# Fourteen gate tiles move into the scan of the first mixer, whose products go on four quarters of the array

**Trace summary.** How to read it: one execution, slowest core, us unless ns; L and a number is a source line. 1 busy time by engine, 2 the same in 40 slices (tenths; PEclk the granted TensorE clock), 3 DMA queues, 4 the chain that set the end, 5 groups by cost and what they waited for, 6 DMA issues and landing times. The chain is left out here.

```text
span 3751.3 us, 80899 instructions
## 1 busy us (share of the span) xinstructions
PE 3210.4 (86%) x33564; PEld 2675.7 (71%) x33564; DVE 1609.8 (43%) x2654; ACT 944.7 (25%) x1831; POOL 572.1 (15%) x615
## 2 busy tenths in 40 slices
PE   8999999888897979999999568888969995988873
PEld 6878777788775768999999457777859773544431
DVE  3155654334335633111989436665544424111113
ACT  2022311122132212100554234444421110211111
POOL 1000000000001000000323044445410001222222
PEclk9999999999998998999999679999979997999997
DMA  4335455321136333332554321111035238999997
GB/s 126 93 119 195 165 202 190 101 54 45 57 129 229 108 105 96 94 96 93 176 173 145 102 79 46 53 53 42 26 110 167 73 88 341 418 419 417 413 412 296
DMA packets 314850, 595.26 MB, mean 159 GB/s; under 512 B 56993, under 2 KB 221706, under 8 KB 285590
## 3 DMA queue, kind: packets, MB, share of 16 engines
q1 hardware_dynamic: 263348, 455.68, 34.3%
q10 hardware_dynamic: 40329, 118.90, 9.0%
q0 software_dynamic: 10928, 17.08, 1.3%
HBM read 472.36 MB, written 139.97 MB: 163 GB/s over the span
## 5 line engine op out<-in xcount | busy, mean ns | idle before, releaser
L3304 PE MATMUL ex_bank_ps<-ex_w_gate_up_sb,ex_xT_sb 128*64 128x256 f32 x2240 | 282.9, 407 | 87.9 <-DMA ex_w_gate_up_sb<-in_w_up_e 82.1
L3304 PEld LDWEIGHTS ex_bank_ps<-ex_w_gate_up_sb,ex_xT_sb 128*64 128x64 f32 x2240 | 166.0, 141 | 216.9 <-issue 125.7
L260 DVE CAST in_w_hi_sb<-in_w_sb 128x1024 fp32r<-128x1024 f32 x119 | 81.9, 688 | 549.4 <-PE in2n_bank_ps L272 268.1
L272 PE MATMUL in2n_bank_ps<-in_h_hi_sb,in_w_hi_sb 128*128 128x352 f32 (+3 forms) x696 | 224.8, 323 | 2.1 <-DVE in_h_lo_sb L401 2.1
L272 PE MATMUL in2n_bank_ps<-in_h_lo_sb,in_w_hi_sb 128*128 128x352 f32 (+3 forms) x696 | 224.2, 322 | 0.0
L272 PE MATMUL in2n_bank_ps<-in_h_hi_sb,in_w_lo_sb 128*128 128x352 f32 (+3 forms) x696 | 223.7, 321 | 0.0
L1474 PE MATMUL mix_bank_ps<-mix_y_hi_sb,mix_wb_hi_sb 128*128 128x512 f32 (+2 forms) x480 | 170.7, 356 | 56.5 <-DVE mix_y_lo_sb L1705 44.8
L3495 DVE TENSOR_TENSOR ex_hidden_sb<-ex_silu_g_sb,ex_bank_ps 128x128 f32<-128x128 f32 x70 | 20.1, 287 | 443.7 <-ACT ex_silu_g_sb L3356 443.7
L1635 POOL TENSOR_TENSOR mix_y_lo_sb<-mix_raw_sb,mix_y_hi_sb 128x1024 fp32r<-128x1024 f32 (+1 forms) x8 | 20.0, 2498 | 1152.1 <-ACT mix_y_hi_sb L1561 1152.1
L272 PE MATMUL qkv_tile_bank_ps<-in_h_hi_sb,in_w_hi_sb 128*128 128x352 f32 (+1 forms) x576 | 186.0, 323 | 8.8 <-DVE qkv_ones_r_sb L1867 7.9
L272 PE MATMUL qkv_tile_bank_ps<-in_h_lo_sb,in_w_hi_sb 128*128 128x352 f32 (+1 forms) x576 | 185.4, 322 | 0.0
(11 more groups left out here) (480 smaller groups left out, 8166.7 us busy)
## 6 DMA issues: line engine op xcount, KB each, us to landing
ex_w_gate_up_sb<-in_w_gate_e SPq DMA_DIRECT2D x70, 1024.0 KB, 19.9
ex_w_gate_up_sb<-in_w_up_e SPq DMA_DIRECT2D x70, 1024.0 KB, 29.8
ex_w_down_sb<-in_w_down_e SPq DMA_DIRECT2D x70, 1024.0 KB, 29.6
in_w_sb<-in_w_in SPq DMA_DIRECT2D x118, 512.0 KB
scr_pT<-in_o_sb ACTq DMA_DIRECT2D x65, 512.0 KB
scr_p2T<-in_o_sb ACTq DMA_DIRECT2D x52, 520.0 KB
qkv_x_sb<-scr_p2T SPq DMA_DIRECT2D x8, 1560.0 KB, 8.1
mix_gate_sb<-scr_pT SPq DMA_DIRECT2D x24, 512.0 KB, 3.5
```

The lines of the kernel that those rows point to most:

```text
L260: dve.tensor_copy(self.w_hi[:, s, :, 0:width], w).then_inc(self.w_hi_rdy, 1)
L272: last = pe.matmul(self.psum(s, n)[:width, 0:m], w_[:, s, k, 0:width], h_[:, k, a:a + m], start=(k == 0 and z == 0), stop=(k == KT - 1 and ...
L3304: last = t.matmul(bank[m * BT:(m + 1) * BT, GU_B + b % 2, 0:2 * P], xT[:, s, k, at:at + BT], wgu[:, ws, :, k, m::M], start=(k == 0), stop= ...
```

**Timings so far.**

- time, median of 3 runs: 3744.97 us (3739.28 to 3747.4)
- the profiled execution's own time: 3753.08 us
- its span: 3751.3 us
- TensorE busy, share of the span: 3210.4 us, 86%
- VectorE, ScalarE, GpSimd busy: 1609.8, 944.7, 572.1 us
- granted TensorE clock, mean: 0.938
- instructions: 80899

**Task.**

```python
SEQ, D_MODEL, N_HEADS_A, HEAD_A = 1024, 1024, 8, 64
N_GATE_IN = 3 * D_MODEL            # the gate columns of w_in: 24 tiles of 128

def _rwkv7_step(state, inp):
    r_t, w_t, k_t, v_t, a_t, b_t = inp
    sa = jnp.einsum('bhvk,bhk->bhv', state, a_t)
    state = (state * w_t[:, :, None, :] + sa[..., None] * b_t[:, :, None, :]
             + v_t[..., None] * k_t[:, :, None, :])
    y_t = jnp.einsum('bhvk,bhk->bhv', state, r_t)
    return state, y_t
...
y = (y - mean) * lax.rsqrt(var + GN_EPS)      # per head, then gain, bias, bonus, silu(z)
```

**Patch.** The 24 gate tiles are divided anew: four beside the convolution, four beside the pooling, fourteen in the scan (one in each of the chunks 0 to 13), two beside the normalisation. In the scan, the four pairs of heads are split in two: each product of one pair of pairs keeps its halves ("straight"), that of the other crosses from the lower to the upper partitions and back, into another bank, so that the two use all four quarters; `gv` and `U` stay on two. The identity is added to a power ahead of its product by GpSimd for the crossed pairs. Between nine groups of the chain TensorE does slices of the gate tile, of three matmuls each, two slices as a rule; VectorE splits the next tile's weight in three parts between rounds; ScalarE stores the two pieces apart. The other three stages have their loops over tiles rearranged, and the normalisation takes its four blocks in two pairs, with the same functions of ScalarE side by side.

```diff
+    def split_in_parts(self, dve, i, u):
+        ...
+        yield dve.tensor_copy(hi, w).then_inc(self.w_hi_rdy, 1)
+        dve.wait_ge(self.w_hi_rdy, self.number(i, u) + 1)
+        yield dve.tensor_tensor(lo[:, 0:KT // 2, :], w[:, 0:KT // 2, :], hi[:, 0:KT // 2, :].bitcast(F32), ALU.subtract)
+        yield dve.tensor_tensor(lo[:, KT // 2:, :], w[:, KT // 2:, :], hi[:, KT // 2:, :].bitcast(F32), ALU.subtract).then_inc(self.w_split, 1)
+
+    def slices(self, pe, i, u, first_done, first_free):
+        s = self.place(u)
+        pe.wait_ge(self.w_split, self.number(i, u) + 3)
+        if u:
+            pe.wait_ge(first_free, u)
+        for n, (a, m) in enumerate(self.pcs):
+            if n:
+                pe.wait_ge(self.evac, self.number(i, u) + 2)
+            for k in range(KT):
+                for z, (w_, h_) in enumerate(((self.w_hi, self.h_hi), (self.w_hi, self.h_lo), (self.w_lo, self.h_hi))):
+                    last = pe.matmul(self.psum(s, n)[:, 0:m], w_[:, s, k, :], h_[:, k, a:a + m],
+                                     start=(k == 0 and z == 0), stop=(k == KT - 1 and z == 2))
+                if k == KT - 1:
+                    last.then_inc(self.mm_done if n else first_done, 1)
+                yield
...
 def rwkv_scan(...)
+        order = [("gb",), ("nT",), ("tok",), ("gk",), ("NT", 1), ("v",), ("NT", 2), ("gv",), ("P", 1)]
+        for r in rounds[2:]:
+            order += [("NT", r), ("P", r - 1)]
+        order += [("P", ROUNDS)]
...
+            def product(b, at, pitch, p, i, o, *operands, w=None):
+                x, a = (0, p) if i(p, half[0]) == o(p, half[0]) and p >= HERE else (p // HERE, p % HERE)
+                for n, (lhsT, rhs_) in enumerate(operands):
+                    for h in half:
+                        out = bank[o(p, h), b + x, at + a * pitch:at + a * pitch + (w or pitch)]
+                        last = t.matmul(out, lhsT(i(p, h), p), rhs_(i(p, h), p), start=(n == 0), stop=(n == len(operands) - 1))
+                    yield last
...
+            def products(b, at, w, i, o, *operands):
+                for p in range(HERE):
+                    straight, last = together(*[product(b, at, w, m, i, o, *operands) for m in (p, p + HERE)])
+                return straight, last
...
+            for c in range(RCH):
+                slices = tiles.slices(t, 0, c, first_done, first_free) if c < tiles.per else iter(())
+                more = iter(order if c + 1 < RCH else ())
...
+                upto("gb")
+                recur(c, "U")
+                fill(2)
+                upto("nT")
+                recur(c, "dS")
+                fill(2)
+                upto("gk")
+                recur(c, "Y")
+                fill(2)
+                upto("v")
+                fill(2)
+                upto("gv")
+                fill(1)
+                upto("P", 1)
+                fill(1)
+                for r in rounds[1:-1]:
+                    upto("P", r)
+                    fill(2)
+                if c + 1 < RCH:
+                    recur(c + 1, "rhs")
+                upto("P", ROUNDS)
+                fill(16)
...
+        @block.gpsimd
+        def _(g):
+            ...
+                    go.step(g.tensor_tensor(nti[:, r % 2, :, :], nn[:, r % 2, pairs[1], 1, :],
+                                            masks[:, EYE, :].unsqueeze(1).broadcast_to([P, HERE, RC]), ALU.add), "NT", r)
...
-        conv_branch(nc, pT, t["conv_taps_cols"], ybT, beside(GATE_AT, GATE_AT + a_third))
-        pool_branch(nc, pT, t["pool_w"][0], t["pool_scale_cols"], c["inv_cnt"], ycT, beside(GATE_AT + a_third, GATE_AT + 2 * a_third))
-        rwkv_scan(nc, ar_d, bk_d, v_d, wc_d, c["chunk_masks"], yT_d)
-        rwkv_finish(nc, yT_d, bonus_d, sz_d, t["gn_w_cols"], t["gn_b_cols"], c["blockmean"], c["gn_eps"], yaT, beside(GATE_AT + 2 * a_third, N_IN))
+        conv_branch(nc, pT, t["conv_taps_cols"], ybT, some(4))
+        pool_branch(nc, pT, t["pool_w"][0], t["pool_scale_cols"], c["inv_cnt"], ycT, some(4))
+        rwkv_scan(nc, ar_d, bk_d, v_d, wc_d, c["chunk_masks"], yT_d, some(14))
+        rwkv_finish(nc, yT_d, bonus_d, sz_d, t["gn_w_cols"], t["gn_b_cols"], c["blockmean"], c["gn_eps"], yaT, some(2))
```

More of the change, by code:

```diff
@@ L278, in store, with share @@
+    def share(self, j, turns):
+        return range(self.per * j // turns, self.per * (j + 1) // turns)
     def store(self, act, i, u, width=P, func=ACT.Copy):
@@ L457, in _ @@
         def _(sp):
[L458 to L465, removed]
+            sp.dma_start(taps[:, :, :], conv_w.rearrange("(j p) w -> p j w", p=P)).then_inc(tp, 16)
@@ L467, in _ @@
+            for j in range(CT):
+                if j >= 2:
+                    sp.wait_ge(out_rdy, j - 1)
+                sp.dma_start(inp[:, j % 2, :, :], src[j * P:(j + 1) * P, :, :]).then_inc(ld[j % 2], 16)
+                for u in tiles.share(j, CT):
+                    tiles.load(sp, 0, u + 1)
         @block.tensor
         def _(pe):
-            with pe.Fori(0, CT) as j:
-                for u in range(tiles.per):
-                    tiles.product(pe, j, u)
+            for u in range(tiles.per):
+                tiles.product(pe, 0, u)
@@ L473, in _ @@
         @block.scalar
         def _(act):
-            act.sem_inc(stored, 16)
-            with act.Fori(0, CT) as j:
-                act.wait_ge(ld, j * 16 + 16)
-                act.wait_ge(out_rdy, j + 1)
[L479 to L485, removed]
@@ L486, in _, with gate, put @@
-            act.wait_ge(stored, 16 * (CT + 1))
+            def gate(j):
+                act.wait_ge(ld[j % 2], 16 * (j // 2) + 16)
+                if j >= 2:
+                    act.wait_ge(out_rdy, j - 1)
+                act.activation(sz[:, j % 2, :], inp[:, j % 2, 3, :], ACT.Silu).then_inc(silu, 1)
+            def put(j):
+                act.wait_ge(out_rdy, j + 1)
+                act.dma_start(ybT[j * P:(j + 1) * P, :], o[:, j % 2, :]).then_inc(stored[j % 2], 16)
+            gate(0)
@@ L488, in _ @@
+            gate(1)
+            for j in range(CT):
+                put(j)
+                if j + 2 < CT:
+                    gate(j + 2)
+                for u in tiles.share(j, CT):
+                    tiles.store(act, 0, u)
+            for q in stored:
+                act.wait_ge(q, 16 * (CT // 2))
         @block.vector
         def _(dve):
-            dve.sem_inc(out_rdy, 1)
             dve.memset(cu[:, 0:pad], 0.0).then_inc(step, 1)
             dve.wait_ge(step, 1)
[L493 to L496, removed]
+            dve.wait_ge(tp, 16)
@@ L497, in _ @@
+            for j in range(CT):
+                s = j % 2
+                dve.wait_ge(ld[s], 16 * (j // 2) + 16)
                 c = Steps(dve, step, j * 5 + 1)
-                c.then(dve.tensor_tensor(cu[:, pad:pad + SEQ], inp[:, 1, :], inp[:, 2, :], ALU.mult))
-                c.then(dve.tensor_scalar(y[:, 0, :], cu[:, 0:SEQ], taps_j[:, 0:1], None, ALU.mult))
+                c.then(dve.tensor_tensor(cu[:, pad:pad + SEQ], inp[:, s, 1, :], inp[:, s, 2, :], ALU.mult))
+                c.then(dve.tensor_scalar(y[:, 0, :], cu[:, 0:SEQ], taps[:, j, 0:1], None, ALU.mult))
@@ L504, in _ @@
                 assert c.n == 5
                 dve.wait_ge(silu, j + 1)
[L506 to L509, removed]
+                if j >= 2:
+                    dve.wait_ge(stored[s], 16 * (j // 2))
+                dve.tensor_tensor(o[:, s, :], y[:, W % 2, :], sz[:, s, :], ALU.mult).then_inc(out_rdy, 1)
@@ L512, in pool_branch @@
+                for u in tiles.share(j, CT):
+                    tiles.split(dve, 0, u + 1)
 def pool_branch(nc, pT, pool_w, pool_scale, inv_cnt_d, ycT, tiles):
@@ L545, in _ @@
             zp = pT[POOL_AT + C_BR:POOL_AT + 2 * C_BR, :].rearrange("(g p) t -> p g t", p=P)
-            for n in range(tiles.per):
-                tiles.load(sp, 0, n + 1)
+            tiles.load(sp, 0, 1)
             sp.dma_start(u[:, :, pad:], up).then_inc(ld, 16)
@@ L553, in _ @@
                 sp.dma_start(inv[:, g, :], inv_cnt_d[g:g + 1, :].broadcast_to([P, SEQ])).then_inc(ld, 16)
-            for g in range(1, G):
-                for n in range(tiles.per):
-                    tiles.load(sp, g, n + 1)
+            for n in range(1, tiles.per):
+                tiles.load(sp, 0, n + 1)
             for g in range(G):
@@ L566, in _ @@
                 act.activation(sz[:, g, :], z[:, g, :], ACT.Silu).then_inc(silu, 1)
-            for g in range(G):
-                for n in range(tiles.per):
-                    tiles.store(act, g, n)
+            for n in range(tiles.per):
+                tiles.store(act, 0, n)
         @block.vector
@@ L586, in _ @@
             for g, win in enumerate(POOL_WINDOWS):
-                for n in range(1, tiles.per):
-                    tiles.split(dve, g, n)
                 if g == 0:
+                    tiles.split(dve, 0, 1)
                     dve.wait_ge(ld, 16 * n_ld)
@@ L597, in _ @@
                 dve.wait_ge(pooled_rdy, g + 1)
```

(234 more changed lines are left out.)

374 lines of the change are left out of this document (205 added, 169 removed).

**Forecast.** TensorE was taken to bound all four stages from convolution to normalisation. The three branch stages save 141 us and the scan takes 60 more, so 81 us are saved: 3664 us, range 3620 to 3708.

**Outcome.** Run time went down by 1.6%.

The changed kernel takes 3685.37 us, median of four runs, beside 3743.22 us before; three of the four are 3681.21, 3682.69 and 3688.05 us, and the fourth (4167.64 us, at a granted clock of 0.723 on the whole run) is left out of the comparison. The ratio of those three (3684 us in the mean) is 0.9842, with a 95% interval of 0.9822 to 0.9861: some 59 us less. It is faster, inside the range that was forecast, but by 59 us and not by 81.

What follows compares the result with a forecast made beforehand.

Steps and rivals of the forecast that it cites:

- The forecast's own case for a slower kernel: Scan: if quarters don't overlap beside tiles, a chunk costs 29 us, the scan 446, the kernel about 3762; slower had chance 0.04.
- The sum: All four stages: convolution, pooling and normalisation save 141 us together, the scan takes 60 more, so 81 us saved.
- The scan: Scan stage: fourteen chunks of 22 us, two without a tile at 15, first preparation 10; about 348 us, 60 more than 288.
- The part of the quarters: Scan chain: products on four quarters start 15 ns apart instead of about 31, falling to about 8 us a chunk.
- The 3 us: Scan chunk with a tile: estimated 3 us for changes of array shape and waits that two triples don't cover.
- The convolution: Convolution stage: gives up four gate tiles, some 44 us less a little for first loads and boundaries; 42 us saved.
- The pooling: Pooling stage: gives up four gate tiles of 11.1 us each; 44 us saved.
- TensorE bounds all four stages: Convolution branch to end of group normalisation: TensorE is busy 96, 98, 249 and 104 us of 107, 108, 288 and 122.
- The normalisation: Normalisation stage: gives up six tiles, 67 us, but then hangs on its VectorE and ScalarE chain; 55 us counted.
- The tiles only fill the waits: Scan: the 81 us saved come mostly from the four quarters; the moved gate tiles only fill waits, 22 us a chunk against 15.

**Why the prediction was right, and where it missed.**

The kernel became faster by 59 us, and the main cause is that the scan's products run on four quarters of TensorE's array instead of two. With the same kernel held to two quarters, all else alike, it took 3770 us, 0.66% more than the kernel before the change: the four quarters are worth 84 us, more than the whole gain. The forecast's own case for a slower kernel, quarters that don't overlap, was 3762 us with 29 us a chunk; the run gave 28.3 us a chunk.

The move of the fourteen tiles by itself came out about even, by an estimate from the same traces. A chunk of the scan takes 22.3 us with a tile and 13.8 without, so the tiles cost the scan 14 times 8.5, some 119 us, and the three stages that gave them up became 119 us shorter (40.8, 32.4 and 46.0). Without tiles the scan would be some 57 us shorter than before, which is nearly the whole gain. Held to two quarters a tile costs a chunk 12.1 us (28.3 against 16.2), so beside the tiles the four quarters are worth the 84 us and not only the 57. The estimate rests on the one chunk without a tile beside the next one's preparation; no run has four quarters with the tiles left where they were.

- **The sum, right in part by offset.** The forecast had the stages give up 141 us and a tile cost the scan 7 us (22 us a chunk against 15), 98 us in all: 43 us were to come from the move and 38 from the shorter scan. The move brought about nothing and the shorter scan about 57. That the total stayed in the range is in part luck, as the two errors go opposite ways.
- **The scan, right.** It was said that a chunk with a tile would take 22 us, made of 8 us of products on four quarters, 11.1 of the tile and 3 of changes and uncovered waits. It takes 22.3, and the scan is 62.5 us longer where 60 were forecast. The part of the quarters was worked out from the second mixer's matmuls, 15 ns from one to the next; held to two quarters a chunk takes 28.3 us, 6.0 more. The 3 us were only estimated, and no trace before the change shows them; with the 8 they make 11, and 11.2 us are left beside the tile. The timeline of the changed kernel gives most of the 3, by an estimate from one pair of changes: going to the wide matmuls of a slice and back costs some 0.3 us (the last narrow pair to the first wide matmul takes 0.15 us instead of 0.06, the first wide one 0.34 to the next instead of 0.23, and 0.09 us more pass on the way back), and nine such changes make 2.6 us. The Trainium skill, page "TensorEngine Tiling (Array Packing)", section "Key Properties", says that a change of tiling mode drains TensorE; the trace agrees, with these 0.3 us a pair. A chunk without a tile was put at 15 us and takes 13.8. The whole scan was put at 348 us and takes 355.5; the difference of 62.5 is close to 60 also because the scan before was taken as 288 us and was 293.0.
- **The convolution, right.** Four tiles of 11.1 us less were counted as 42 us; the stage is 40.8 us shorter.
- **The pooling, wrong by 12 us.** The step that failed is "TensorE bounds all four stages", carried over to a stage that had lost half of its tiles: 44 us were counted and 32.4 came. The stage's inputs land 22 us after its start, before and after; TensorE then had one tile of 11 us to do where it had had two, and idled 13.2 us until the first pooled product. When two tiles were put ahead of that product, the stage went from 73.5 us to 67.5. What is left, about 6 of the 12 us, goes by the trace of that run to VectorE's chain behind the landing: TensorE waited 5.0 us for VectorE to split the next tile's weight, and VectorE was busy 10.6 of the 10.9 us from the landing to the end of that wait. No run shortens that chain, so this part is read from the trace and not shown by a change.
- **The normalisation, wrong by 9 us.** It was said that the chain of VectorE and ScalarE would hold the stage, and 55 us were counted; 46 came. TensorE no longer holds it, being busy 43 of 75 us, but neither does the work of the other two, 25 and 20 us: the second pair of blocks waits for inputs whose transfers start only when the first pair gives its buffers back. With buffers for all four blocks the stage took 61.6 us instead of 74.3, and the whole kernel 3674 us.
- **"The tiles only fill the waits", sized too favourably.** A tile was to cost the scan 7 us and costs 8.5. That it costs less than its 11.1 is because the slices between the groups cover what the chain leaves idle, 3.6 us of 13.8 in a chunk without a tile, and that this hangs on the slices was not seen: with the tile in one piece at the end of each chunk the kernel took 3749 us and the whole gain was gone. The chunk read there takes 27.1 us, 4.8 more than in slices: TensorE idles 4 us in a chain of 14.6, and the tile runs 12.5 us instead of 11.1 at a granted clock of 0.88 where the sliced chunk has 1.00.

So the convolution and the scan came out within 3 us, the scan by offset in part, and the 24 us between the 81 of the forecast and the 57 of the four stages are nearly all in the two stages (12 and 9 us) that TensorE ceased to fill once their tiles were gone.

**What to carry to other kernels.**

Filler work moved out of a stage saves its whole time only as long as the engine that does it still sets the stage: read when the inputs land and how long the other engines' chain is, and leave as much filler as covers both. Set what the filler frees in its old place against what it costs in the new one: here both were some 119 us, and the gain came from the array's other two quarters. A chain of small dependent products takes filler more cheaply in slices between its groups (8.5 us a tile here) than in a block (13.3 in the chunk read).

**What the runs showed of the hardware.**

- TensorE does not start matmuls of different quarters strictly in the order of the program. With the straight matmuls of a product listed ahead of the crossed ones, eight records of each, the first crossed ones started 0.03 us after the first straight ones, before the next straight one at 0.06 us. The Trainium skill, page "TensorE: Matmul & The Clock Gate", section "The mechanism", says that matmuls start and end in program order; here the trace differs, and the measurement decides. Listing order alone did not keep two quarters apart here.
- After a chain of 15.3 us in which TensorE idled 4.7, the wide matmuls of the tile in one piece first started 0.42 us apart, about twice the 0.23 to 0.24 us to which they came later: the granted clock was 0.58 over the tile's first 3.7 us and 1.00 over the next 9, so it began at the lower of the clock's two levels (1.2 GHz instead of 2.4). In the kernel with slices, which left TensorE no idle time in a chunk with a tile, the granted clock was 1.00 over that chunk and over the 280 us around it (700 to 980 us).
